# Elementwise work of two recurrent column tiles in the down pass of the block before, and two operations on other engines

**Trace summary.** The page is one execution under the profiler, slowest core; times in us unless marked ns, Lnnn a source line. Parts: engine busy times, 40 slices in busy tenths (PEclk is TensorE's granted clock), DMA queues, the critical chain, the costliest instruction groups (busy, mean ns, idle before and its releaser), DMA issues.

```text
span 1422.8 us, 21431 instructions; the slowest of 8 cores (1419.4 to 1422.8 us)
## 1 busy us (share of the span) xinstructions
PE 1293.1 (91%) x7696; PEld 641.2 (45%) x7696; DVE 552.4 (39%) x930; ACT 547.3 (38%) x721; POOL 119.9 (8%) x229
## 2 busy tenths in 40 slices
PE   3799999956667999999999999999799999999997
PEld 2444444422223444444444444455566644444444
DVE  2412122347887631212332222257655453211233
ACT  3711111358897631111341112143688754111122
POOL 2111100001111100000001111110000001000000
PEclk9799999978776999999999999999999999999999
DMA  8999770215778964651338998950200336463002
GB/s 187 168 170 165 136 122 15 38 30 78 111 116 141 173 112 82 109 93 30 60 59 133 162 164 133 170 100 23 60 2 2 61 60 111 82 104 60 1 15 104
DMA packets 41662, 133.14 MB, mean 94 GB/s; under 512 B 7704, under 2 KB 10960, under 8 KB 41432
## 3 DMA queue, kind: packets, MB, share of 16 engines
q0 software_dynamic: 33168, 119.81, 51.6%
q1 hardware_dynamic: 7664, 11.73, 2.6%
q10 hardware_dynamic: 728, 0.23, 0.1%
HBM read 245.22 MB, written 6.32 MB: 177 GB/s over the span
## 4 chain that ended last, share of the span: by engine, by line
PE 76%; ACT 11%; DVE 7%; issue 5%; ACTq 1%; DMA 1%; DVEq 0%
PE pss L571 40%; PE pss L606 20%; PE pss L957 3%; PE pss L815 2%; PE pss L982 2%; PE pss L913 2%; ACT s_hT L1098 2%; DVE s_xn L1450 1%; PE pss L700 1%; PE pss L488 1%; ACT s_ra L1223 1%; ACT s_ra L1217 1%; ACT s_tm L1228 1%; PE pss L713 1%; ACT s_tm L1226 1%
## 5 line engine op out<-in xcount | busy, mean ns | idle before, releaser
L571 PE MATMUL pss<-s_hT,s_unit 128*128 128x512 bf16 x2816 | 617.5, 381 | 7.7 <-ACT s_hT L1098 5.4
L571 PEld LDWEIGHTS pss<-s_hT,s_unit 128*128 128x128 bf16 x2816 | 274.5, 98 | 338.5 <-issue 15.4
L606 PE MATMUL pss<-s_act,s_unit 128*128 128x512 bf16 x1408 | 308.9, 379 | 0.0
L1565 DVE TENSOR_TENSOR s_act<-s_sg,pss 128x512 bf16<-128x512 f32 x176 | 120.5, 687 | 467.7 <-PE pss L571 435.8
L1164 ACT ACTIVATE s_sg<-pss 128x512 f32<-128x512 f32 x176 | 104.4, 596 | 454.1 <-PE pss L571 454.1
L606 PEld LDWEIGHTS pss<-s_act,s_unit 128*128 128x128 bf16 x1408 | 137.2, 98 | 161.8
L1080 ACT ACTIVATE s_sq<-s_xT 128x512 bf16<-128x512 f32 x104 | 63.8, 628 | 277.2 <-DVE s_xT L1467 270.4
L1467 DVE SCALAR_TENSOR_TENSOR s_xT<-pss,s_coefg,s_xT 128x512 f32<-128x512 f32 x96 | 70.8, 749 | 209.4 <-PE pss L606 185.6
L1304 ACT ACTIVATE s_PT<-pss,s_maskb 128x1024 bf16<-128x1024 f32 x96 | 103.3, 1113 | 27.4 <-PE pss L957 26.6
L1993 POOL DMA_DIRECT2D s_unit<-ffn_w_gu x88 | 46.8, 541 | 520.4 <-PE pss L571 206.1
L700 PE MATMUL pss<-s_hT,s_unit 128*128 128x512 bf16 x256 | 67.6, 429 | 8.9 <-ACT s_hT L1098 7.4
(11 more groups left out here) (176 smaller groups left out, 850.8 us busy)
## 6 DMA issues: line engine op xcount, KB each, us to landing
s_unit<-ffn_w_gu POOLq DMA_DIRECT2D x88, 512.0 KB, 9.7
s_unit<-mod_w POOLq DMA_DIRECT2D x72, 512.0 KB, 10.4
s_unit<-ffn_w_down POOLq DMA_DIRECT2D x32, 704.0 KB, 7.0
s_xtok<-xin SPq DMA_DIRECT2D x8, 512.0 KB, 11.4
s_unit<-lru_w_in POOLq DMA_DIRECT2D x16, 256.0 KB, 6.4
s_unit<-att_w_qkv POOLq DMA_DIRECT2D x6, 512.0 KB, 15.5
s_unit<-lru_w_out POOLq DMA_DIRECT2D x4, 512.0 KB, 8.5
s_unit<-att_w_o POOLq DMA_DIRECT2D x4, 512.0 KB, 6.3
```

The costliest lines, as they stand in the source:

```text
L571: mm = PE.matmul(ps[b][:], sv[:, dc, g, :], hT[:, dc, half(tt)], start=(dc == 0), stop=(dc == DC - 1))
L606: mm = PE.matmul(ps[b][:], sv[:, fc, :], act[tt][:, fc, :], start=(fc == 0), stop=(fc == FC - 1))
L1565: DVE.tensor_tensor(out=act[tt][:, j, :], in0=sg[k % 4][:], in1=p[:], op=ALU.mult).then_inc(prod_at[f], 1)
```

**Starting point.**

| | us |
|---|---|
| median of 3 runs (1423.87 to 1425.77) | 1425.18 |
| the profiled execution | 1423.84 |
| its span, slowest core (cores 1419.4 to 1422.8) | 1422.8 |
| PE busy | 1293.1 (91%) |
| DVE busy | 552.4 (39%) |
| ACT busy | 547.3 (38%) |
| POOL busy | 119.9 (8%) |

**Computes.**

```python
xp = xp + 0.5 * sub_gate(mp, 0) * swiglu(sub_in(xp, g, mp, 0), ffn_w_gu[layer, 0], ffn_w_down[layer, 0])
hp = sub_in(xp, g, mp, 1)                       # RMS norm, scale, shift

def rglru_block(xn, w_in, conv_w, conv_b, gate_w, gate_b, lam, w_out, h0):
    xb, yb = jnp.split(xn @ w_in, 2, axis=-1)
    xc = centred_dwconv(xb, conv_w, conv_b)     # 4 taps over time
    gates = sigmoid(block_diagonal(xc, gate_w) + gate_b)   # r and i, for two directions
    log_a = LRU_C * r * jax.nn.log_sigmoid(lam)
    a = jnp.exp(log_a)
    u = jnp.sqrt(-jnp.expm1(2.0 * log_a)) * (i * xc)
    hf, hf_last = linear_scan(a[0], u[0], h0[:, 0], False)
    hb, hb_last = linear_scan(a[1], u[1], h0[:, 1], True)
    y = (hf + hb) * jax.nn.gelu(yb)
    return y @ w_out, jnp.stack([hf_last, hb_last], axis=1)
```

**Patch.** Three things are changed; what is computed stays the same.

First, for the column tiles 0 and 1 (`N_EARLY`) and tokens 0 to 509 (`EARLY_T`; the taps reach two tokens ahead of 512), the work from x to the forward scan is issued in the second down pass of the first block: `pe_early`, `act_early`, `dve_early`. In the recurrent block these two tiles then work on tokens 510 to 1023 only (`t0`), the backward scan and the states as before. The roots of the early part lie in the half of `hT` that isn't written yet (`early_root`), so `act_lru` waits for their use. In that pass the ring has banks 4 and 5 only, `lead` is 0 instead of 1 on ACT and DVE, and the last sum of squares of the first half is issued after 8 matmuls of the first tile instead of after it.

Second, GpSimd adds the two directions for tiles 0 to 6, each at a fixed place of the list of loads, and DVE makes the product with gelu one tile later in one instruction. For tile 7 DVE does both as before.

Third, DVE instead of ACT copies xc to bf16, right after the taps, and ACT's `conv_own(dc+1)` moves ahead of the tanh of tile dc.

Beside it semaphores are merged (`coef_at`, `gcoef_at`, `raw_out`, and `rstd_at` for the last token's root), `lru_at` counts 6 a tile with `dirs_added` and `y_at` for the rest, and buffers lie in another order; `st_tok` is `xc[0]`.

```diff
@@ pe_ffn, down pass @@
+                if f == 0 and tt == 1:
+                    banks.skip.update((0, 1, 2, 3))
...
+                        if f == 0 and tt == 1 and do == 0 and fc == 8:
+                            pe_sumsq(s + 1, 0, 7)
...
+                    if f == 0 and tt == 1:
+                        pe_early(do)
@@
+        def pe_early(do):
+            if do == 2:
+                for dc in range(N_EARLY):
...
+                    b, n, freed = banks.take(("x early", dc), freed=(conv_at, CONV_STEP * (dc + 1)), fixed=2 * dc)
...
+                    PE.wait_ge(h_at[N_LRU], 8)
+                    for d2 in range(DC):
+                        mm = PE.matmul(ps[b][:], sv[:, d2, :], hT[:, d2, half(0)], start=(d2 == 0), stop=(d2 == DC - 1))
+                    mm.then_inc(full[b], 1)
+            elif do in (3, 4):
+                dc = do - 3
+                PE.wait_ge(xcb_early, dc + 1)
...
+                for ab in range(4):
+                    b, n, freed = banks.take(("gate early", dc, ab), freed=(gate_early, dc * 4 + ab + 1),
+                                             fixed=(1, 3, 6, 7)[ab])
...
+                    PE.matmul(ps[b][:, 0:EARLY_T], gw[:, ab, dc, :], xcb[dc][:, 0:EARLY_T],
+                              start=True, stop=True).then_inc(full[b], 1)
@@ pe_lru: inproj(dc, 0) and gates(dc) for dc < 2 @@
+                for tt in range(1 if g == 0 and dc < N_EARLY else 0, TT):
...
+                    if late(dc):
+                        PE.matmul(ps[b - 1][:, late(dc):H], gw[:, ab, dc, :], xcb[dc % 2][:, late(dc):H],
+                                  start=True, stop=True)
+                    for tt in range(1 if late(dc) else 0, TT):
@@ act_ffn @@
-            act_norm(s + 1, 1, f < 3)
+            act_norm(s + 1, 0 if f == 0 else 1, f < 3)
@@ act_early(do): after the square of residual (1, do) @@
+            if do == 2:
+                own(0)
+                own(1)
+                gates(0)      # 4 tanh, 2 exp of 510 columns
+            elif do == 3:
+                gates(1)
...               # 2 squares of both directions
+            elif do == 4:
...               # 2 roots
@@ act_lru @@
+            ACT.wait_ge(lru_early, 4 * N_EARLY - 1)
...
-                ACT.activation(out=xcb[k][:], in_=xc[k][:], func=AF.Copy).then_inc(xcb_at, 1)
+                if 2 <= dc + 1 < DC:
+                    conv_own(dc + 1)
...               # 4 tanh
-                if 2 <= dc + 1 < DC:
-                    conv_own(dc + 1)
@@ dve_early(do): after residual (1, do) and the sum of squares @@
+            if do == 2:
+                for dc in range(N_EARLY):
+                    DVE.wait_ge(c0_early, dc + 1)
+                    dve_conv(dc, 0, 2, conv_early)
+                    DVE.wait_ge(conv_early, CONV_STEP * (dc + 1))
+                    DVE.tensor_copy(out=xcb[dc][:, 0:EARLY_T], in_=xc[dc][:, 0:EARLY_T]).then_inc(xcb_early, 1)
+            elif do == 3:
+                u(0)
+            elif do == 4:
+                u(1)
+            elif do == 6:
+                dve_early_scan(0)     # edge, product, forward scan
+            elif do == 7:
+                dve_early_scan(1)
@@ dve_lru @@
+            def as_bf16(dc):
+                DVE.wait_ge(conv_at, CONV_STEP * (dc + 1))
...
+                DVE.tensor_copy(out=xcb[dc % 2][:, t0:T], in_=xc[dc % 2][:, t0:T]).then_inc(xcb_at, 1)
...
+            def product(dc):
+                U, G = iu[dc % 2], gy[dc % 4]
+                DVE.wait_ge(dirs_added, ADDED * (dc + 1))
+                DVE.wait_ge(gy_at, dc + 1)
+                DVE.tensor_tensor(out=yT[:, dc, :], in0=U[:, 0, :], in1=G[:], op=ALU.mult).then_inc(y_at, 2)
...
             conv(0)
+            as_bf16(0)
             for dc in range(DC):
                 if dc + 1 < DC:
                     conv(dc + 1)
+                    as_bf16(dc + 1)
                 dve_mods(MOD_AT_LRU[dc], MOD_AT_LRU[dc + 1])
+                if dc > 0:
+                    product(dc - 1)
                 scans(dc)
+            last_product()
@@ pool_program @@
+            add_ahead_of = {("wix", 4): 0, ("mod", 29): 1, ("wix", 6): 2, ("mod", 35): 3, ("wig", 6): 4,
+                            ("mod", 43): 5, ("wlo", 1): 6}
             for key in loads:
+                if key in add_ahead_of:
+                    dc = add_ahead_of[key]
+                    U = iu[dc % 2]
+                    POOL.wait_ge(lru_at, LRU_STEP * (dc + 1))
+                    POOL.tensor_tensor(out=U[:, 0, :], in0=U[:, 0, :], in1=U[:, 1, :],
+                                       op=ALU.add).then_inc(dirs_added, 1)
```

More of the change, by code:

```diff
@@ L209, in build_program @@
         xT = sb("xT", [128, DC, T], F32)
+        with contextlib.ExitStack() as es:
+            early_root = sb("early_root", [128, DC, H], F32, es)
         hT = sb("hT", [128, DC, T], BF16)
@@ L333, in build_program, with late, early_half, early_root_of @@
         oT = hT
-        st_tok = tm[1][:, 0, :]
+        N_EARLY, EARLY_T = 2, H - 2
+        def late(dc):
+            return EARLY_T if dc < N_EARLY else 0
+        def early_half(tile):
+            return tile[:, :, 0:EARLY_T].rearrange("p d (h c) -> p d h c", h=2)
+        def early_root_of(dc):
+            return early_root[:, 4 * dc:4 * dc + 4, 256:256 + EARLY_T // 2].rearrange("p (d h) c -> p d h c", h=2)
+        st_tok = xc[0]
         def half(tt):
@@ L690, in inproj @@
                 PE.wait_ge(s_in, want)
-                if g == 0:
+                if g == 0 and dc < N_EARLY:
+                    b, n, freed = banks.take(("x", dc), freed=(conv_at, CONV_STEP * (dc + 1)), fixed=2 * dc + 1)
+                    if freed:
+                        PE.wait_ge(*freed)
+                elif g == 0:
                     b, n = take_pair(("x", dc), 2 * (dc % 2), (conv_at, CONV_STEP * (dc + 1)))
@@ new lines, in by_segment, with dve_early, u @@
+        def by_segment(tile, first, step, n):
+            a = tile[:]
+            return bass.AP(a.tensor, a.offset + first, [a.ap[0], [step, 2], [SEG, n]])
+        def dve_early(do):
+            def u(dc):
+                DVE.wait_ge(gate_early, 4 * (dc + 1))
+                U, C = iu[dc][:, :, 0:EARLY_T], xc[dc][:, 0:EARLY_T]
+                DVE.scalar_tensor_tensor(out=U, in0=U, scalar=1.0, in1=C.unsqueeze(1).broadcast_to([128, 2, EARLY_T]),
+                                         op0=ALU.add, op1=ALU.mult).then_inc(lru_early, 1)
+            if do == 2:
+                for dc in range(N_EARLY):
+                    DVE.wait_ge(c0_early, dc + 1)
[10 more added lines that the diff above has]
+                dve_early_scan(1)
@@ L1601, in conv @@
-                DVE.wait_ge(c0_at, dc + 1)
-                for i, (o, x, w) in enumerate(taps):
-                    if i > 0:
-                        DVE.wait_ge(conv_at, CONV_STEP * dc + i)
-                    DVE.scalar_tensor_tensor(out=o, in0=x, scalar=w, in1=o, op0=ALU.mult,
-                                             op1=ALU.add).then_inc(conv_at, 1)
-            def by_segment(tile, first, step, n):
-                a = tile[:]
-                return bass.AP(a.tensor, a.offset + first, [a.ap[0], [step, 2], [SEG, n]])
+                DVE.wait_ge(c0_at, dc + 1)
@@ new lines, in conv @@
+                if dc < N_EARLY:
+                    DVE.wait_ge(conv_early, CONV_STEP * (dc + 1))
+                dve_conv(dc, 2 if dc < N_EARLY else 0, NSEG, conv_at)
+            def as_bf16(dc):
+                DVE.wait_ge(conv_at, CONV_STEP * (dc + 1))
+                if dc >= 2:
+                    b, n = banks.at["gate", (dc - 2) * 4 + 3]
+                    DVE.wait_ge(full[b], n + 1)
+                t0 = late(dc)
+                DVE.tensor_copy(out=xcb[dc % 2][:, t0:T], in_=xc[dc % 2][:, t0:T]).then_inc(xcb_at, 1)
```

221 lines of the change are left out of this document (144 added, 77 removed).

**Predicted.** PE bounds the down pass; in the pairs ACT and DVE are nearly full and PE's gates wait for ScalarE's xc copy. Terms -1.1 - 5.5 - 2.5 = -9.1 give 1414.7 profiled, 1416 median; own range 1411 to 1421, with rivals to 1428.

**After the run.** Change in run time: -0.64%.

The changed kernel takes 1415.62 us (median of 4 runs, 1414.28 to 1417.84) against 1425.18 (three runs) beside it: ratio 0.9936, 95% interval [0.9917, 0.9956]. A later comparison in five rounds gave 1416.22 against 1423.64: 0.9944 [0.9931, 0.9956]. The profiled execution takes 1414.28, its slowest core 1413.0.

A forecast was written before the change was run, and what follows sets the result against it.

The forecast's parts named there:

- Down pass: First block's last down pass, on PE's path: x 3.5, gates 1.75 and bank wait 2.6, 7.85 later in sum.
- Bank wait: PE waits 2.6 us before the down pass's third tile, which reuses the first's bank; bounds 0 to 4.8.
- Tiles 0 and 1: First two recurrent tiles: they give back the down pass's 9.1 and only 1.1 more, tanh 2 at 347.9.
- rival (b): Pairs stay at 36.86 if modulations reach DVE 2.75 later (lower clock or late weights): 1424, chance 0.14.
- both drains: Early part's losses: PE's bank wait (2.6) and 48 in-order matmuls (12.21), the latter losing half the elementwise gain.
- The pairs: Pairs of recurrent tiles: 34.1 instead of 36.86 each, a gain of 2.76 a pair, 5.5 in two.
- The chain through PE and the modulations: Round a pair, gelu, gates, x, modulations, product, u and own tap take 34.1, deciding over DVE's 33.8.
- The add: GpSimd's sum of the two directions, taken at 2.35 each, bounds 1.22 and 4.7, beside the taps.
- Last tile: From tanh 6 to tanh 7: 17.6 instead of 20.1, a gain of 2.5.
- Rival (a): GpSimd's add holds DVE's taps, cast or product up: +5.1 to 1430 at 3.7 per add, chance 0.18.
- (c): More gain: no bank wait (-2.6) and pairs at 33.1 (-2), giving 1411.5; chance 0.08.
- nothing moves behind the last tile: From tanh 7 through tile 7's root and scans, and behind it, nothing moves; merged semaphores cost nothing.

The follow-up runs named there:

- e_noearly: Changed kernel without the early part, nothing of the recurrent stage done in the down pass, residual again one tile ahead: 1411.5 us, ratio 0.9913.
- e_lead1: Changed kernel with VectorE's second-half residual again one tile ahead of the eight xn in the first block's last down pass: 1412.3 us, 0.9922.
- e_gy0: Changed kernel with gy(0)'s 16 matmuls moved ahead of tile 0's gates and its gelu ahead of tanh 0: 1412.2 us, 0.9912.
- e_xcb_act: Changed kernel with the bf16 copy of xc back on ScalarE behind the root, own tap behind the tanh again: 1424.3 us, 1.0003.
- e_add_dve: Changed kernel with the sum of the two directions back on VectorE behind its scans, none on GpSimd: 1419.5 us, 0.9961.
- e_pool_busy: Changed kernel with four more GpSimd adds of 512 columns into scratch behind each of the first five direction sums: 1421.7 us (one run).

**Why the prediction came out as it did.**

*The time* (1416 forecast, 1415.6 and 1416.2 measured) was met, but with steps off in both directions.

*Down pass: held.* Bank wait 2.6 forecast, 2.68 measured; x 3.5 and 3.62; the first Ln at 253.4 and 253.52, the residuals at 261.6 and 261.64; the table load of 1.28 before the second rstd is there. Missed was the clock behind the wait: 1.68 more for that tile on some cores. Xn of the second half came at 303.28, not 301.5.

*Tiles 0 and 1: the step that failed.* Tanh 2's load was to lie 1.1 earlier than before; it came 0.74 later (349.72; mean over the cores 0.9 later). The terms on this core: 1.7 from that clock, so the 48 matmuls ended at 335.77, 1.8 after the 334.0 forecast; behind them nothing was made up. The clock isn't all of it: on the six cores without it tanh 2 begins at 132.9 to 135.3 of the table's count, before at 133.1 to 133.9. Four of these six have a wait that no core of the kernel before has there, nor of e_noearly: PE stands 0.56 to 2.10 us for modulation weights in tile 1, on core 2 the longest:

```profile
343.41 0.54 PE L529 MATMUL pss<-s_scs,s_unit 128*128 128x1 bf16 x16 [2.10 <-DMA s_unit<-mod_w]
```

There tanh 2 begins at 133.8 to 135.3. On the two cores with neither it begins at 132.9 and 133.0, 0.5 before the old mean where 1.1 was forecast. The forecast put this wait at nothing for tile 1 and named late weights in rival (b) alone. Behind the number lies a larger fault: I walked all edits as one path and never priced the early part alone. e_noearly has the new pairs' gain in tiles 0 and 1 too (tanh 2 at 129.8, 3.7 before the kernel before), and the early part takes 4.5 of it back. The text had seen both drains, the bank wait and the 48 matmuls ("half of what was gained on the elementwise engines is lost here, since PE is in order"), but not that together they cost more than the early part brings; e_lead1 and e_gy0 show that.

*The pairs: the number held, the bound in one of the two.* 68.2 forecast for two, 349.72 to 417.94 is 68.2 (mean 67.3, a gain of 6.3 where 5.5 was forecast). That the copy held PE's gates is shown by e_xcb_act; the 33.2 us of the earlier trace rows are those of all eight tiles, not of the one pair that the prediction speaks of. The chain through PE and the modulations that was to decide at 34.1 a pair shows in the first pair (33.9). In the second (33.4) VectorE's own work bounds, since e_add_dve's two adds come through whole. The copy was taken at 0.95 and took 0.70; against that, VectorE stood up to 3.2 us before modulations. The add took 2.36, forecast 2.35. The estimate from the Trainium skill (GPSIMD Engine Reference, section "Elementwise — side-by-side cycle accounting"), 2.25, is 5% under.

*Last tile: a term mis-sized.* From tanh 6's load to tanh 7 it is 18.6, forecast 17.6, before 20.1. Gelu of tile 7 waits for its gy matmuls until 434.43, 16.5 behind that load where 15.4 was forecast. PE's rows give the difference: the 32 matmuls took 9.92 (424.08 to 434.00) where 9.27 was taken over, and gelu began 0.43 behind their end. Gelu and gates behind it took 2.1, forecast 2.2.

*Rival (a)* did not come, for the reason that the forecast gave: in both profiles of the changed kernel none of the 112 adds lies beside a copy, product, u or scan, and the taps beside them keep their 1.28. e_pool_busy shows its mechanism, at about 1 us for a copy or product that meets an add. *Rival (b)* came in part, as the modulations' 3.22 in the first pair (1.80 of it PE's wait for their weights) and as the late weights in tile 1; *(c)* did not.

*Not foreseen:* 2.9 in the attention. That nothing moves behind the last tile was wrong there, and this made up for what tiles 0 and 1 and the last tile missed: 9.1 forecast, 7.7 measured up to block 2. So that the time came within 1 us of the forecast is in part luck.

**What to carry to other kernels.**

Price each part of a change by itself along the path, not only their sum: here one edit (a copy moved off the engine whose next step it had to wait for, with the own tap beside it) was worth 9.9, more than the whole gain, and another cost 4.2. Work that was moved into PE's shadow was a loss here as long as PE waited for a bank in that pass and then stood in order behind 48 matmuls; mending both gave 3.3 and 3.7. Put GpSimd's elementwise work beside VectorE operations that read PSUM, not beside SBUF copies and products.

**What the runs showed of the hardware that I had not expected.**

A pause of PE of 2.68 us before one tile was followed by the lower clock, and a tile of 6.59 instead of 4.91, on two and six of eight cores; without the pause (e_lead1) no core shows it. So such a pause can have a second price in the granted clock. And VectorE starts some operations 0.35 us late with nothing visible to wait for. These places lie 128 instructions apart in its stream, at 12 of 17 such places of the kernel before and 6 of 17 of the changed one, the same on all eight cores and in both profiles of each. In the kernel before one of them stood in front of a pause of PE behind which the clock then mostly fell. So a change of VectorE's stream in one stage can move such a place in another. Why it is every 128 instructions, and why not at all of them, stays open.
